# Stick-breaking scores of two heads in 64-row tiles, a unit's work in blocks over three bank pairs

## What was changed

The scores of the stick-breaking heads are made in row tiles of 64 partitions: the keys of the second head are loaded with their halves exchanged (low on 0 to 63, high on 64 to 127), and each product takes 64 rows, head 0 on one half and head 1 on the other. Three products are made for a bank and head: high queries and low queries with high keys, then, on the other half of the rows, high queries with low keys; the product of the two low parts is left out. A semaphore that TensorE raises itself stands between the products of the two halves. A unit's work is issued in blocks: scores of both heads, transposes of both heads, value products. Scores and transposes share a ring of three bank pairs instead of two for scores and one for transposes. The sigmoid writes to SBUF (gated) and the scan reads from there. The lambdas of the differential heads share the memory of squares.

```diff
...
+def load_crossed_keys(sp, k, qk_scratch, p, a, b, done):
+    row = rows_of(p)[1]
+    for m in range(2):
+        for part in range(2):
+            half = (part + m) % 2
+            sp.dma_start(k[half * HEAD_DIM:(half + 1) * HEAD_DIM, m, a:b].bitcast(F32),
+                         qk_scratch[part, row + m * HEAD_DIM:row + (m + 1) * HEAD_DIM, a:b]).then_inc(done, 16)
...
+def groups_of(segs):
+    found = [[], []]
+    for bank in range(2):
+        runs = []
+        for seg in segs:
+            a, b = max(seg["at"], 4 * bank), min(seg["at"] + seg["tiles"], 4 * bank + 4)
+            if a < b:
+                first = seg["key_tile"] + a - seg["at"]
+                runs.append((seg["tile"], slice(a * P, b * P), slice(first * P, (first + b - a) * P), first + b - a == seg["tile"] + 1))
+        for n, run in enumerate(runs):
+            found[n].append((bank, run))
+    return found
...
-        z = [memory.enter_context(nc.psum_tensor(f"h_z{s}", [P, CHUNK], F32)) for s in range(2)]
-        t_bank = memory.enter_context(nc.psum_tensor("h_t", [P, CHUNK], F32))
+        ring = [memory.enter_context(nc.psum_tensor(f"h_z{s}", [P, CHUNK], F32)) for s in range(3)]
...
+        scores_in, turned_in, held_by, place = {}, {}, [None, None, None], 0
+        for i in range(len(pieces) + 2):
+            for m in range(2):
+                if i < len(pieces):
+                    slot = m if i < 2 else place % 3
+                    scores_in[2 * i + m], held_by[slot] = (slot, held_by[slot]), ("gated", 2 * i + m + 1)
+                    place += i >= 2
+            for m in range(2):
+                if 0 <= i - 2:
+                    slot = place % 3 if i <= len(pieces) else 2
+                    turned_in[2 * (i - 2) + m], held_by[slot] = (slot, held_by[slot]), ("evacuated", 2 * (i - 2) + m + 1)
+                    place += 1
         def shadow(seg, m):
...
+            def stick_scores(t):
...
-                    pe.wait_ge(S["scanned"], e - 1)
+                for e in t["steps"]:
+                    holder = scores_in[e][1]
+                    if holder is not None:
+                        pe.wait_ge(S[holder[0]], holder[1])
+                outs, keys, ends, rows = [ring[scores_in[e][0]] for e in t["steps"]], k_st[s], [None, None], (slice(0, HEAD_DIM), slice(HEAD_DIM, P))
+                def products(low, part, run):
+                    tile, cols, found, _ = run
+                    for m in range(2):
+                        own = rows[(m + low) % 2]
+                        ends[m] = pe.matmul(outs[m][:, cols], query_of(s)(m, part, tile)[own], keys[own, m, found],
+                                            start=not low and part == 0, stop=bool(low))
+                def masks(low, run):
+                    _, cols, _, diagonal = run
+                    for m in range(2 if diagonal else 0):
+                        own = rows[(m + low) % 2]
+                        pe.matmul(outs[m][:, cols.stop - P:cols.stop], ident_bf[own], strict[own], start=False, stop=False)
+                begun, (first, second) = t["crossed"], groups_of(t["segs"])
+                for _, run in first:
+                    products(0, 0, run)
+                    masks(0, run)
+                    products(0, 1, run)
+                    ends[1].then_inc(S["crossed"], 1)
+                for bank, run in first:
+                    pe.wait_ge(S["crossed"], begun + bank + 1)
+                    masks(1, run)
+                    products(1, 0, run)
+                    if second and second[0][0] == bank:
+                        ends[1].then_inc(S["crossed"], 1)
+                for _, run in second:
+                    pe.wait_ge(S["crossed"], begun + 3)
+                    products(0, 0, run)
+                    masks(0, run)
+                    products(0, 1, run)
+                    ends[1].then_inc(S["crossed"], 1)
+                    pe.wait_ge(S["crossed"], begun + 4)
+                    masks(1, run)
+                    products(1, 0, run)
+                for m in range(2):
+                    ends[m].then_inc(S["scored"], 1)
...
             def stick_turn(step):
                 e = step["e"]
+                slot, holder = turned_in[e]
                 pe.wait_ge(S["multiplied"], e + 1)
-                if e:
-                    pe.wait_ge(S["evacuated"], e)
+                if holder is None:
+                    pe.wait_ge(D["evacuated"], diff_units)
                 else:
-                    pe.wait_ge(D["evacuated"], diff_units)
+                    pe.wait_ge(S[holder[0]], holder[1])
                 for j in range(CHUNK_TILES):
-                    mm = pe.transpose(t_bank[:, j * P:(j + 1) * P], work[step["slot"]][:, j * P:(j + 1) * P], ident[:])
+                    mm = pe.transpose(ring[slot][:, j * P:(j + 1) * P], work[step["slot"]][:, j * P:(j + 1) * P], ident[:])
                 mm.then_inc(S["transposed"], 1)
...
             def breaking(i):
                 cur, turning, applying, closing = piece_at(i), piece_at(i - 2), piece_at(i - 3), closing_at(i - 4)
-                if cur is None and turning is None:
-                    pe.wait_ge(S["scanned"], len(sticks))
-                    ahead()
+                if cur is not None:
+                    stick_scores(cur)
                 for m in range(2):
-                    if cur is not None:
-                        stick_scores(cur, m)
                     if turning is not None:
                         stick_turn(sticks[turning["steps"][m]])
-                    if applying is not None:
-                        stick_apply(applying, m)
-                    if m == 0 and closing is not None:
-                        lay(closing)
+                    if turning is pieces[-1] and m == 0:
+                        pe.wait_ge(S["evacuated"], len(sticks) - 2)
+                        ahead()
+                if closing is not None:
+                    lay(closing)
+                if applying is not None:
+                    stick_apply(applying)
...
+                if e >= 2:
+                    act.wait_ge(S["scanned"], e - 1)
+                act.activation(gated[e % 2][:], ring[scores_in[e][0]][:], ACT.Sigmoid, scale=-1.0).then_inc(S["gated"], 1)
...
-                act.activation(attn_t[step["buf"]][:], t_bank[:], ACT.Copy).then_inc(S["evacuated"], 1)
+                act.activation(attn_t[step["buf"]][:], ring[turned_in[e][0]][:], ACT.Copy).then_inc(S["evacuated"], 1)
...
                 for m in range(2):
                     if cur is not None:
                         gate(cur["steps"][m])
+                for m in range(2):
                     if turning is not None:
                         stick_evacuate(sticks[turning["steps"][m]])
-                    if m == 0 and closing is not None:
-                        settle(closing)
+                if closing is not None:
+                    settle(closing)
...
-                    done = dve.tensor_tensor_scan(buffer[:, a:b][:, ::-1], z[m][:, cols_of(seg)][:, ::-1],
+                    done = dve.tensor_tensor_scan(buffer[:, a:b][:, ::-1], gated[m][:, cols_of(seg)][:, ::-1],
...
```

More of the change, by code:

```diff
@@ L748, in attention_programs @@
         neg_lam = sb("h_neglam", [P, 1])
-        lambdas, lam_prod = sb("h_lambdas", [P, 4, HEAD_DIM]), sb("h_lamprod", [P, 2, HEAD_DIM])
+        lambdas, lam_prod = squares[:, 0:4, :], squares[:, 4:6, :]
         lam_dot, lam_exp = sb("h_lamdot", [P, 2]), sb("h_lamexp", [P, 2])
@@ L753, in attention_programs @@
         lifted = [sb(f"h_lifted{s}", [P, GROUP]) for s in range(2)]
+        gated = [sb(f"h_gated{m}", [P, CHUNK]) for m in range(2)]
         assert nc.sbuf_base <= H["free"]
@@ L772, in attention_programs @@
         names = ["scored", "gated", "scanned", "multiplied", "transposed", "evacuated", "applied", "ones_ready",
-                 "lifted", "laid", "squared", "summed", "norm_chain", "normed", "g_ready"]
+                 "lifted", "laid", "crossed", "squared", "summed", "norm_chain", "normed", "g_ready"]
         S = {n: sem(f"h_s_{n}") for n in names}
@@ L804, in stat @@
             return 2 * m + c if seg["two"] else 4 + m
-        sticks, pieces = [], []
+        sticks, pieces, crossed = [], [], 0
         for p in range(DIFF_PAIRS, PAIRS_OF_MAPS):
@@ L814, in attention_programs @@
                                        use=None if closes is None else 4 * p + closes))
+                    pieces[-1]["crossed"] = crossed
+                    crossed += 4 if groups_of(segs)[1] else 2
                     sticks += [dict(m=m, e=2 * i + m, z=m, slot=(2 * i + m) % 4, buf=2 * ((i + 1) % 2) + m, segs=segs)
@@ L861, in load @@
                 load_queries(sp, q_last[s], qk_scratch, p, LAST_TILE, SEQ, 0, late_keys[s])
-                load_keys(sp, k_st[s], qk_scratch, p, HALF_SEQ, SEQ, late_keys[s])
-                load_keys(sp, k_st[s], qk_scratch, p, 0, HALF_SEQ, early_keys[s])
```

(48 more changed lines are left out.)

## The computation

```python
z = jnp.einsum('bqhd,bkhd->bhqk', qb, k) * scale
strict = key_idx[None, :] < q_idx[:, None]
log_beta = jax.nn.log_sigmoid(z)
log_1mb = jnp.where(strict, jax.nn.log_sigmoid(-z), 0.0)
later = lax.cumsum(log_1mb, axis=3, reverse=True) - log_1mb
a = jnp.where(strict, jnp.exp(log_beta + later), 0.0)
return jnp.einsum('bhqk,bkhd->bqhd', a, v)
```

## The kernel as it stood

| | |
|---|---|
| median of three runs | 2859.27 us |
| the profiled execution's own time | 2860.66 us |
| its span | 2858.8 us |
| TensorE busy, share of the span | 2788.6 us, 98% |
| VectorE / ScalarE / GpSimd busy | 1894.1 / 1471.7 / 861.9 us |
| stick-breaking stretch | about 912 to 1362 us |
| of 1000 to 1050 us busy: TensorE, VectorE, ScalarE, GpSimd | 50.00, 36.97, 36.11, 39.59 us |
| granted TensorE clock there | 1.00 |

### One profiled run, no edit

How to read it: one execution, slowest core, us unless ns; L and a number is a source line. 1 busy time by engine, 2 the same in 40 slices (tenths; PEclk the granted TensorE clock), 3 DMA queues, 4 the chain that set the end, 5 groups by cost and what they waited for, 6 DMA issues and landing times.

```text
span 2858.8 us, 51825 instructions
## 1 busy us (share of the span) xinstructions
PE 2788.6 (98%) x19192; PEld 2449.8 (86%) x19192; DVE 1894.1 (66%) x2800; ACT 1471.7 (51%) x2572; POOL 861.9 (30%) x947
## 2 busy tenths in 40 slices
PE   7999999999999999999999999999999999999998
PEld 6888778878888877777899999998889998999886
DVE  6214430087777777777577877787478877878656
ACT  5112221177777666666455545554355555655444
POOL 1832222066776786776002221111100000011110
PEclk9999999999999999999999999999999999999999
DMA  5489897466554523520559999999757784899984
GB/s 195 137 191 225 211 231 170 119 156 148 113 133 107 119 60 75 119 82 16 199 164 331 323 284 289 283 285 290 197 165 235 241 252 157 256 328 300 253 230 158
DMA packets 303337, 559.42 MB, mean 196 GB/s; under 512 B 32272, under 2 KB 70160, under 8 KB 301968
## 3 DMA queue, kind: packets, MB, share of 16 engines
q1 hardware_dynamic: 262768, 463.06, 51.0%
q0 software_dynamic: 39072, 92.30, 17.4%
q10 hardware_dynamic: 1312, 1.64, 0.2%
HBM read 449.91 MB, written 197.13 MB: 226 GB/s over the span
## 4 chain that ended last, share of the span: by engine, by line
PE 70%; DVE 4%; DMA 2%; ACT 2%; issue 1%; POOL 1%; SPq 0%; DVEq 0%; ACTq 0%; POOLq 0%
PE f_ps L2507 26%; PE f_ps L2391 19%; PE h_z L714 5%; PE h_o L1003 5%; PE h_z L717 5%; PE h_t L981 4%; PE h_o L939 3%; PE h_t L924 2%; DVE f_wlo L1880 1%; DMA f_wraw<-sums_scratch 1%; PE h_z L716 1%; DVE h_negmax L1178 1%; PE f_ps L2431 0%; PE f_ps L2417 0%; DVE f_xsum L2093 0%
## 5 line engine op out<-in xcount | busy, mean ns | idle before, releaser
L1880 DVE TENSOR_TENSOR f_wlo<-f_wraw,f_whi 128x512 fp32r<-128x512 f32 x834 | 574.7, 690 | 234.1 <-ACT f_whi L1873 232.3
L1873 ACT ACTIVATE f_whi<-f_wraw 128x512 fp32r<-128x512 f32 x834 | 520.8, 627 | 393.8 <-PE f_ps L2507 254.3
L2507 PE MATMUL f_ps<-f_hi_s,f_whi 128*128 128x256 f32 x1408 | 391.2, 278 | 7.1 <-DVE f_up L2232 7.1
L2507 PE MATMUL f_ps<-f_lo_s,f_whi 128*128 128x256 f32 x1408 | 391.7, 278 | 0.0
L2507 PE MATMUL f_ps<-f_hi_s,f_wlo 128*128 128x256 f32 x1408 | 389.8, 277 | 0.0
L1364 POOL TENSOR_TENSOR h_work<-h_more 128x1024 f32<-128x1024 f32 (+7 forms) x192 | 264.7, 1395 | 115.6 <-DVE h_more L1264 115.6
L2507 PE MATMUL f_ps<-f_hi_a,f_whi 128*128 128x256 f32 x1056 | 292.0, 276 | 1.0 <-DVE f_second L2232 1.0
L2507 PE MATMUL f_ps<-f_hi_a,f_wlo 128*128 128x256 f32 x1056 | 291.6, 276 | 0.0
L2507 PE MATMUL f_ps<-f_lo_a,f_whi 128*128 128x256 f32 x1056 | 291.6, 276 | 0.0
L2507 PEld LDWEIGHTS f_ps<-f_hi_s,f_whi 128*128 128x128 f32 x1408 | 264.4, 188 | 8.8 <-DVE f_wlo L1880 4.4
L1264 DVE TENSOR_TENSOR_SCAN h_more<-h_z,h_zero 128x1024 f32<-128x1024 f32 (+7 forms) x128 | 231.7, 1812 | 59.4 <-ACT h_z L1096 56.9
(11 more groups left out here) (203 smaller groups left out, 6448.2 us busy)
## 6 DMA issues: line engine op xcount, KB each, us to landing
f_wraw<-in_w_stream SPq DMA_DIRECT2D x394, 256.0 KB, 4.3
f_wraw<-sums_scratch SPq DMA_DIRECT2D x352, 256.0 KB, 4.8
sums_scratch<-in_w_stream POOLq DMA_DIRECT2D x132, 256.0 KB, 5.4
act_scratch<-f_act SPq DMA_DIRECT2D x88, 256.0 KB, 4.0
combined_acts<-f_act SPq DMA_DIRECT2D x88, 256.0 KB, 5.2
f_wraw<-down_sums SPq DMA_DIRECT2D x88, 256.0 KB, 3.5
f_piece<-combined_acts SPq DMA_DIRECT2D x88, 256.0 KB, 3.1
down_sums<-in_w_stream POOLq DMA_DIRECT2D x66, 256.0 KB, 6.3
```

Source lines behind the costliest of these rows:

```text
L1873: act.activation(w_hi[ring][:], w_raw[ring][:], ACT.Copy).then_inc(S["hi_split"], 1)
L1880: dve.tensor_tensor(w_lo[ring][:], w_raw[ring][:], w_hi[ring][:].bitcast(F32), ALU.subtract).then_inc(S["lo_split"], 1)
L2507: mm = pe.matmul(outs[i], w[ring][:, col], a[name][:, c, :], start=(c == 0 and m == 0), stop=(c == 3 and m == 2))
```

## Measured

Change in run time: +4.5%.

The changed kernel takes 2993.98 us, the median of 4 runs (2993.72 to 2994.18), against 2864.49 us for the kernel before (4 runs, 2856.62 to 2872.22): a ratio of 1.0452, 95% interval 1.0418 to 1.0486. It is slower by about 130 us. The profiled execution took 2993.72 us with a span of 2991.9 us.

A forecast was written before the change was run, and what follows sets the result against it. The prediction took TensorE to bound the stick-breaking stretch; 0.46 + 0.20 - 0.15 - 0.20 = 0.31 us a unit over 68 units, 21 us and a little more at the ends, gave 2836 us, between 2811 and 2864.

The forecast's parts named there:

- the kernel is bound by TensorE: Stick-breaking stretch: TensorE busy 50.00 of 50 us, ScalarE 36.11, VectorE 36.97, so a unit's gain there should reach the end.
- the sum: Per unit of the stick-breaking stretch: 0.46 + 0.20 - 0.15 - 0.20 = 0.31 us gained; over 68 units 21 us.
- The rival that was named: Stick-breaking score products: row tiles don't run together, twelve stream where eight did, 0.92 us more a unit, about 2910 us; slower 0.17.
- the other terms: Per unit: 0.20 us gained from fewer changes between kinds of work; 0.15 lost on TensorE's own products, 0.20 on transposes.
- A gain of 0.31 us a unit: Net forecast for each of 68 stick-breaking units, including 0.46 us for streaming six products where eight streamed.
- The wait of the second head's transposes for the first head's sigmoid: Transposes take the bank pair a 1.01 us sigmoid has just read; the first head's cover 0.96; cost 0.2 us a unit.
- the term for TensorE's waits on its own products: TensorE waits for its high products before the low ones, more where two query tiles share a bank; 0.15 us a unit.

## Review

### Why the prediction was wrong

**The main cause.** The change moved the output of the sigmoid from PSUM to SBUF, so that the scan read two SBUF inputs, the sigmoids and a broadcast zero, instead of one. From then on a scan on VectorE and a difference on GpSimd could hardly run at the same time: whichever began second stood until the other was all but done. With that part of the change alone in the kernel before, the time was 2991.17 us, against 2993.98 us for the whole change and some 2864 us before: the whole loss of 130 us. With the change whole but GpSimd filling the same tiles with zeros, which reads nothing, it was 2853.74 us; with the sigmoid alone moved to SBUF but the scan's second input in PSUM, 2863.57 us, as before.

The size follows from the rows of the kernel before. Its 192 scans had 231.7 + 90.6 = 322 us and its 192 differences 264.7 us, 587 us together, in a stretch of some 450 us; that fits only if they overlap. In strict turn they need 587 us, 137 more than the stretch had; the time grew by 130 us. The turns are not quite strict: in the changed kernel a scan that began during a difference was longer by what the difference still had to run, less 0.11 to 0.21 us.

The Trainium skill's page "SBUF — State Buffer", section "Who interferes with whom", says that a VectorE instruction with two SBUF inputs contends with a GpSimd instruction that reads SBUF, not with one that only writes it. In the Trainium skill the same page's section "Summary: rules for kernel authors" adds that the second of the two to issue is fully blocked until the first finishes. The runs agree on the condition: 1024-column scans of 3.31 us on the mean against reads, 2.28 us against fills, 2.29 us with one input in PSUM. They agree on the blocking to within 0.2 us: a scan that began 0.14 us after a difference of 1.89 us, with 1.75 us of it left, was recorded 1.60 us longer than its 2.29.

**The step that failed** is the first: "the kernel is bound by TensorE", "so what a unit gains there should reach the end" (a unit is the work of 128 queries of two heads against 1024 keys, 68 in all). It counted VectorE's 36.97 us of 50 as slack and did not mention GpSimd, which was busy for 39.59 of the same 50. Their sum is 76.6 us of 50: the slack was in their overlap, and the prediction did not ask whether the change lets them go on overlapping. The move of the sigmoid to SBUF has no term in the sum at all, and no part in the rival.

**The rival that was named**, row tiles that do not run together, did not happen. With GpSimd filling, a one-tile unit's scores took 1.86 us in place of 2.34, for twelve products of 64 rows in place of eight of 128; one after the other at 0.23 us, twelve would have taken 2.8. Its price was also added up wrongly: 0.92 us more for the products with the other terms is 0.92 - 0.20 + 0.15 + 0.20 = 1.07 us a unit, 73 us over 68 units, about 2932 us and not 2910. That the measured time is slower too does not bear it out.

**The terms of the sum**, as the run with fills on GpSimd shows them. A gain of 0.31 us a unit was forecast, for all 68. For a unit with one query tile to a bank, two halves of 3.16 us before, the rows shown give 6.32 - 6.01 = 0.31, and the median of 41 such units is 0.28. The wait of the second head's transposes for the first head's sigmoid was put at 0.20 us and was 0.16 to 0.19 in 58 of its 61 rows. Mis-sized was the term for TensorE's waits on its own products, 0.15 us on the average of units: where two query tiles share a bank, as in 24 of the 68 units, they came to 0.57 us a unit, and these units became about 0.2 us longer instead of 0.31 shorter. So 44 x 0.28 - 24 x 0.2 is about 7.5 us saved, not 21. The last products of the stretch came 6.6 us earlier in the profiles (1358.1 against 1364.7), and the time fell by 0.43% (0.28 to 0.57%), to 2853.74 us; by that run the forecast of 2836 us would have been too low by 18 us even without the collision.

**Off the path.** The fall of the mean granted clock to 0.90 goes with TensorE's waiting, and does not set the time. With the sigmoid alone moved to SBUF the mean was 0.96 from 915 to 1475 us, in the changed kernel 0.92, and the scans took equally long from first to last, 567.5 and 567.6 us. With GpSimd filling, TensorE was busy for 407 of the 425 us from 920 to 1345 and the clock was 1.00 there again.

### What to carry to other kernels

Before an operand is moved from PSUM to SBUF, count the SBUF inputs of the VectorE instruction that reads it; where it becomes two, a broadcast scalar included, and GpSimd reads SBUF in the same stretch, add the busy times of the two engines and compare the sum with the stretch (here 76.6 us of 50). Where the waits view names an engine, follow it on to what that engine waits for: here TensorE's waits named ScalarE, ScalarE's the scan, and the scan's GpSimd. A row that is longer than its fellows of the same shape, by about what another engine's instruction still had to run when it began, points to a collision rather than to work.

### What the runs showed of the hardware

A one-element broadcast counts as an SBUF input: replacing only it by a PSUM operand (and add by max) took 1024-column scans from 3.31 to 2.29 us and the kernel from 2991 to 2864 us. GpSimd's small operations suffer too: the power of eight values a partition (h_srstd) took 1.66 us on the mean before and 2.80 in the changed kernel. The other way round it did no harm there: 19 scans that began while such a power still had 0.6 to 1.5 us to run were no longer than before. Fills of GpSimd, which read nothing, took 0.954 us beside such scans, against 0.957 for one in the projections, and the scans 2.28.

Two fp32r products of 64 rows and 512 columns, one for each half of the rows and into different banks, run together. With GpSimd filling, six pairs, with the waits between them, took 1.70 us in a unit without masks (1135.65 to 1137.35), 0.28 a pair, where one product of 128 rows occupied 0.23.
